# Expert choice of tiles 5 and 6 moved into the last tile, the last residual half in two pieces, signalled fillers, and the first experts' rows in three parts

### Which function is being tuned?

```python
xp = xp + jnp.concatenate([att, gm], axis=-1) @ w_out[l]
xp = xp + hier_moe(rmsnorm(xp, norm_ffn_g[l]), *moe_args)
...
def hier_moe(h, w_rg, b_rg, w_re, b_re, w_gate, w_up, w_down):
    g_logits = t @ w_rg + b_rg                     # 4 groups
    g_idx = argmax(g_logits); g_w = softmax(g_logits)[g_idx]
    e_sel = (t @ w_re + b_re)[g_idx]               # 8 experts of that group
    top_w, top_i = top_k(softmax(e_sel), 2)        # two experts, weights normed to sum 1
    ...
    for e in range(N_EXPERTS):                     # 32 experts
        hid = silu(t @ w_gate[e]) * (t @ w_up[e])  # 1024 -> 256
        y = y + combine[:, e:e + 1] * (hid @ w_down[e])
```

### What does the change do?

Tiles 5 and 6 (`T_A` to `T_B`) are chosen inside the last tile. The second half of the last residual is made, squared and transposed in quarters of 256 columns. The router of the last tile takes its chunks in four pairs. Fillers after the table's first part come in four groups, some behind a signal; those after the table come as 4 and, behind `s_idx`, 9 (before: 18), and the 7 ahead of the first expert are gone. The rows of experts 0 and 1 are transposed and split in parts of 2, 4 and 2 chunks, in three banks, and the first piece's low parts come after its high ones. ScalarE writes the table's columns ahead of loading the Silu table. The one-hots of tiles 0 to 4 are made one at a time and earlier.

```diff
+T_B = T - 2
+        FIRST_ROWS = ((0, 2, psT[0]), (2, 6, psT[1]), (6, DC, psG))
+        HALF_ROWS = ((0, 4, psT[0]), (4, DC, psT[1]))
+        def in_thirds(e):
+            return isinstance(e, int) and e < 2
+        def row_parts(e):
+            return 2 * e + (min(e, 2) if isinstance(e, int) else 2)
...
@@ TensorE: last tile
-                    out_chunks(t, h, range(2, 4))
+                    out_chunks(t, h, range(2, 3))
                     route_sum(t - 1)
+                    out_chunks(t, h, range(3, 4))
...
-                    route(t, range(0, DC // 2))
+                    route(t, range(0, 2))
+                    t_h_mid()
+                    route(t, range(2, 4))
                     t_h_high()
-                    route(t, range(DC // 2, DC))
+                    route(t, range(4, 6))
+                    route(t, range(6, DC))
...
             table_part(psZ[0], 0, T_A, True, False)
-            keep_busy(11)
+            keep_busy(4)
+            pe.wait_ge(s_ra, 5)
+            keep_busy(2)
+            pe.wait_ge(s_ra, 6)
+            keep_busy(2)
             pe.wait_ge(s_rv, 4)
...
             counts(psO, T_A, T, False, T - T_A + 1).then_inc(s_rp, 1)
+            keep_busy(3)
...
             table_part(psZ[0], T_A, T, False, True, (1,)).then_inc(s_rp, 1)
-            keep_busy(18)
+            keep_busy(4)
+            pe.wait_ge(s_idx, 3)
+            keep_busy(9)
...
@@ TensorE: gate and up of experts 0 and 1
+                    if first and p == 0:
+                        for c in range(2):
+                            nc.tensor.matmul(psZ[z][:], xg_hi[:, c, :], wg_hi[p][:, :, c, :], start=(c == 0), stop=False)
+                            nc.tensor.matmul(psZ[z][:], xg_hi[:, c, :], wg_lo[k][:, :, c, :], start=False, stop=False)
+                        pe.wait_ge(s_gTv, row_parts(e) + 1)
+                        for c in range(2):
+                            last = nc.tensor.matmul(psZ[z][:], xg_lo[:, c, :], wg_hi[p][:, :, c, :], start=False, stop=False)
+                        n = 6
+                    else:
+                        if first and p == 1:
+                            pe.wait_ge(s_gTa, row_parts(e) + 2)
+                            pe.wait_ge(s_gTv, row_parts(e) + 2)
...
             first_g(0, 0)
-            keep_busy(7)
...
@@ ScalarE
-            choice_first(T_A, T, 2)
-            choice_second(T_A, T, 2)
-            nc.scalar.activation(small[:, 5:6], small[:, 3:4], ACT.Silu)
+            choice_first(T_A, T, 4)
+            choice_second(T_A, T, 4)
             act.wait_ge(s_rv, 4)
             columns(T_A, T)
+            nc.scalar.activation(small[:, 5:6], small[:, 3:4], ACT.Silu)
...
-                copy(xg_hi[:, 0:4, :].rearrange("p c t -> p (c t)"), psT[0][:]).then_inc(s_gTa, 1)
-                act.wait_ge(s_gTp, 2 * e + 2)
-                copy(xg_hi[:, 4:DC, :].rearrange("p c t -> p (c t)"), psT[1][:]).then_inc(s_gTa, 1)
+                for n, (a, b, bank_) in enumerate(FIRST_ROWS if in_thirds(e) else HALF_ROWS):
+                    act.wait_ge(s_gTp, row_parts(e) + n + 1)
+                    copy(xg_hi[:, a:b, :].rearrange("p c t -> p (c t)"), bank_[:, 0:(b - a) * P]).then_inc(s_gTa, 1)
...
@@ VectorE: last tile
                 if last:
+                    one_hot(0, T_A, 1, s_rv)
                     residual(t, 0)
+                    pairs_out(t - 1)
                     gain_mult(0)
-                    pairs_out(t - 1)
+                    logits_out(t - 1)
+                    dve.wait_ge(s_lgo, 2 * T_B)
+                    choose_group(T_A, T_B)
                     sample_columns()
-                    logits_out(t - 1)
-                    one_hots(0, T_A, s_rv)
+                    choose_experts(T_A, T_B)
                     logits_out(T_P)
                     h_sample()
-                residual(t, 1)
+                if not last:
+                    residual(t, 1)
                 if last:
+                    residual_quarter(0)
+                    residual_quarter(1)
+                    square_quarter()
                     h_high()
                     gain_mult(1)
+                    gain_mult(2)
                     logits_out(t)
...
-            choose_group(T_A, T)
-            choose_experts(T_A, T).then_inc(s_rv, 1)
+            choose_group(T_B, T)
+            choose_experts(T_B, T).then_inc(s_rv, 1)
...
@@ GpSimd: normaliser of the last tile
-            rsqrt(small[:, 9 + T_P:10 + T_P], small[:, 6:7], small[:, 8:9], s_r2, extra=small[:, 7:8])
+            link(ptt(small[:, 6:7], small[:, 6:7], small[:, 7:8], ALU.add))
+            pool.wait_ge(s_x1, 2 * T_P + 2)
+            rsqrt(small[:, 9 + T_P:10 + T_P], small[:, 6:7], small[:, 8:9], s_r2, extra=small[:, 9:10])
```

More of the change, by code:

```diff
@@ L779, in _ @@
             sp.wait_ge(s_dn, NE - 3)
-            sp.wait_ge(s_gTp, 2 * NE - 2)
+            sp.wait_ge(s_gTp, row_parts(NE - 1))
             for i in range(T):
@@ L1070, in sample_out @@
                 for j in range(NG // 2):
-                    last = nc.tensor.transpose(psS[:, 512 + j * N_SAMPLE:512 + (j + 1) * N_SAMPLE],
+                    last = nc.tensor.transpose(psS[:, 768 + j * N_SAMPLE:768 + (j + 1) * N_SAMPLE],
                                                vg_t[0:N_SAMPLE, j * P:(j + 1) * P], ident[0:N_SAMPLE, 0:N_SAMPLE])
@@ L1177, in t_h_low, with t_h_mid, t_h_high @@
                 transposes(lambda j: x1(T_P - 1)[:, j * P:(j + 1) * P], 4, psT[1]).then_inc(s_hTp, 1)
-            def t_h_high():
+            def t_h_mid():
                 pe.wait_ge(s_x1, 2 * T_P)
                 pe.wait_ge(s_lgo, 2 * T_P - 1)
-                transposes(lambda j: x1(T_P - 1)[:, (4 + j) * P:(5 + j) * P], 2, psT[0])
+                transposes(lambda j: x1(T_P - 1)[:, (4 + j) * P:(5 + j) * P], 2, psT[0]).then_inc(s_hTp, 1)
+            def t_h_high():
+                pe.wait_ge(s_x1, 2 * T_P + 1)
                 pe.wait_ge(s_hTa, T_P)
@@ L1191, in route @@
                         pe.wait_ge(s_lgo, 2 * t)
-                    else:
+                    elif chunks[0] == 4:
                         pe.wait_ge(s_hTa, T_P + 1)
+                    elif chunks[0] == 6:
                         pe.wait_ge(s_hTv, T_P + 1)
@@ L1344, in gate_up_split @@
                     pe.wait_ge(s_wgl, N_PIECE * e + p + 1)
[L1345 to L1352, removed]
+                    first = in_thirds(e)
+                    if p == (3 if first else 2):
+                        pe.wait_ge(s_gTa, row_parts(e + 1))
+                        pe.wait_ge(s_gTv, row_parts(e + 1))
+                    if first and p == 0:
[10 more added lines that the diff above has]
+                            pe.wait_ge(s_gTv, row_parts(e) + 2)
+                        for c in range(2 * p, 2 * p + 2):
+                            for a, w in ((xg_hi, wg_hi[p][:, :, c % 2, :]), (xg_lo, wg_hi[p][:, :, c % 2, :]),
+                                         (xg_hi, wg_lo[k][:, :, c, :])):
+                                last = nc.tensor.matmul(psZ[z][:], a[:, c, :], w, start=(n == 0), stop=(n == 3 * DC - 1))
+                                n += 1
                     last.then_inc(s_gp if p < N_PIECE - 1 else s_gu, 1)
@@ L1386, in first_g @@
                 if not (isinstance(e, int) and e == 0):
-                    pe.wait_ge(s_gTa, 2 * e)
-                    pe.wait_ge(s_gTv, 2 * e)
-                t_g(k, s_gTp)
+                    pe.wait_ge(s_gTa, row_parts(e))
+                    pe.wait_ge(s_gTv, row_parts(e))
+                if in_thirds(e):
+                    for a, b, bank_ in FIRST_ROWS:
+                        transposes(lambda j: xg[k][:, (a + j) * P:(a + j + 1) * P], b - a, bank_).then_inc(s_gTp, 1)
+                else:
+                    t_g(k, s_gTp)
             def last_d(e, k, halves=(0, 1)):
@@ L1401, in stage4 @@
                 b = k % 2
-                pe.wait_ge(s_gTa, 2 * e + 1)
-                pe.wait_ge(s_gTv, 2 * e + 1)
+                pe.wait_ge(s_gTa, row_parts(e) + 1)
+                if not in_thirds(e):
+                    pe.wait_ge(s_gTv, row_parts(e) + 1)
                 pe.wait_ge(s_wg[k], (e - k + 4) * 8)
@@ L1660, in sample_exps, with square_part @@
                 nc.scalar.activation(st[0:64, 43:44], st[0:64, 41:42], ACT.Exp).then_inc(s_sa, 1)
-            def square_half(h):
-                act.wait_ge(s_x1, 2 * T_P - 1 + h)
-                if h == 0:
+            def square_part(n):
+                act.wait_ge(s_x1, 2 * T_P - 1 + n)
+                if n == 0:
                     act.wait_ge(s_sq2, T_P)
-                nc.scalar.activation(junk2[:, 512 * h:512 * (h + 1)], x1(T_P - 1)[:, 512 * h:512 * (h + 1)], ACT.Square,
-                                     scale=D ** -0.5, accum_out=small[:, 6 + h:7 + h]).then_inc(s_sq2, 1)
+                d, to = ((slice(0, 512), 6), (slice(512, 768), 7))[n]
+                nc.scalar.activation(junk2[:, d], x1(T_P - 1)[:, d], ACT.Square, scale=D ** -0.5,
```

(71 more changed lines are left out.)

### What does the profiler show before the change?

How to read it: one execution, slowest core, us unless ns; L and a number is a source line. 1 busy time by engine, 2 the same in 40 slices (tenths; PEclk the granted TensorE clock), 3 DMA queues, 4 the chain that set the end, 5 groups by cost and what they waited for, 6 DMA issues and landing times.

```text
span 718.1 us, 11970 instructions
## 1 busy us (share of the span) xinstructions
PE 695.5 (97%) x3840; PEld 544.9 (76%) x3840; DVE 554.2 (77%) x872; ACT 451.9 (63%) x712; POOL 153.0 (21%) x156
## 2 busy tenths in 40 slices
PE   7999999999999999999979999999999999999995
PEld 3777877887777677767768888888888888888842
DVE  4775776866868885364766999999999999999867
ACT  6645355364455642223235888988898888898745
POOL 1010010110110311000014233333333333331114
PEclk9999999999999999999999999999999999999998
DMA  9994830330311636646438999999999999998758
GB/s 348 267 310 102 182 88 14 74 88 0 88 60 67 237 116 236 237 149 184 119 138 331 414 410 399 396 385 388 391 391 387 386 400 387 372 411 323 275 185 354
DMA packets 80922, 181.10 MB, mean 252 GB/s; under 512 B 41720, under 2 KB 45984, under 8 KB 72696
## 3 DMA queue, kind: packets, MB, share of 16 engines
q1 hardware_dynamic: 71384, 163.12, 62.9%
q0 software_dynamic: 9216, 16.93, 6.2%
q10 hardware_dynamic: 288, 0.62, 0.3%
HBM read 162.89 MB, written 34.39 MB: 275 GB/s over the span
## 4 chain that ended last, share of the span: by engine, by line
PE 55%; DVE 2%; DMA 2%; issue 1%; ACT 0%; POOL 0%; SPq 0%; POOLq 0%; DVEq 0%; ACTq 0%
PE psZ L1351 25%; PE psS L1378 12%; PE psZ L1081 8%; PE psT L820 4%; DMA yy<-y_d 1%; PE psOG L820 1%; PE psZ L1298 1%; PE psOG L1206 1%; PE psS L1063 1%; PE psT L1169 0%; PE psZ L1369 0%; DMA y_d<-y_t,idx_dst 0%; PE psS L1028 0%; DVE mT_lo L2075 0%; PE psOG L1455 0%
## 5 line engine op out<-in xcount | busy, mean ns | idle before, releaser
L2325 DVE TENSOR_TENSOR wg_lo<-wg,wg_hi 128x1024 fp32r<-128x1024 f32 x128 | 150.6, 1216 | 3.0 <-ACT wg_hi L1487 2.9
L1487 ACT ACTIVATE wg_hi<-wg 128x1024 fp32r<-128x1024 f32 x128 | 128.7, 1061 | 5.1 <-PE psZ L1351 2.7
L1351 PE MATMUL psZ<-wg_hi,xg_hi 128*128 128x512 f32 x256 | 103.0, 402 | 0.6 <-ACT xg_hi L1487 0.6
L1351 PE MATMUL psZ<-wg_hi,xg_lo 128*128 128x512 f32 x256 | 100.6, 393 | 0.0
L1351 PE MATMUL psZ<-wg_lo,xg_hi 128*128 128x512 f32 x256 | 100.5, 393 | 0.0
L890 PE MATMUL psZ<-wi_hi,xT_hi 128*128 128x512 f32 (+1 forms) x240 | 90.0, 375 | 0.7 <-DVE wi_lo L1919 0.7
L2701 POOL DMA_INDIRECT y_d<-y_t,idx_dst x32 | 48.6, 1519 | 189.0 <-ACT y_t L1487 189.0
L2506 DVE TENSOR_TENSOR wd_lo<-wd,wd_hi 128x2048 fp32r<-128x2048 f32 x31 | 71.1, 2292 | 21.4 <-ACT wd_hi L1487 21.4
L890 PE MATMUL psZ<-wi_lo,xT_hi 128*128 128x512 f32 (+1 forms) x240 | 87.3, 364 | 0.0
L890 PE MATMUL psZ<-wi_hi,xT_lo 128*128 128x512 f32 (+1 forms) x240 | 87.3, 364 | 0.0
L2697 POOL DMA_INDIRECT xg<-h_d,idx_src x32 | 58.5, 1827 | 24.5 <-issue 15.0
(11 more groups left out here) (341 smaller groups left out, 1344.5 us busy)
## 6 DMA issues: line engine op xcount, KB each, us to landing
wg<-w_gate SPq DMA_DIRECT2D x32, 1024.0 KB, 9.9
wg<-w_up SPq DMA_DIRECT2D x32, 1024.0 KB, 16.7
wd<-w_down SPq DMA_DIRECT2D x32, 1024.0 KB, 11.5
y_d<-wo_stage SPq DMA_DIRECT2D x1, 4608.0 KB
wi_raw<-w_in SPq DMA_DIRECT2D x4, 1024.0 KB, 14.5
x_t<-x_rows SPq DMA_DIRECT2D x8, 512.0 KB, 4.1
mix_d<-mix_t SPq DMA_DIRECT2D x8, 512.0 KB, 3.0
m_t<-mix_d SPq DMA_DIRECT2D x8, 512.0 KB, 3.7
```

The source lines that it names most:

```text
L1351: last = nc.tensor.matmul(psZ[z][:], a[:, c, :], w, start=(n == 0), stop=(n == 3 * DC - 1))
L1487: return nc.scalar.activation(out, in_, ACT.Copy)
L2325: tt(wg_lo[k][:, :, c, :], wg[k][:, :, c, :], wg_hi[p][:].bitcast(F32), ALU.subtract).then_inc(s_wgl, 1)
```

### How long did it take before?

| | |
|---|---|
| median of 3 runs | 720.35 us (720.07 to 720.62) |
| profiled execution, its own time | 719.84 us |
| its span in the profile | 718.1 us |
| TensorE (PE) busy | 695.5 us, 97% |
| VectorE (DVE) busy | 554.2 us, 77% |
| ScalarE (ACT) busy | 451.9 us, 63% |
| GpSimd (POOL) busy | 153.0 us, 21% |
| mean granted TensorE clock | 0.994 of full speed |

### Faster or slower?

Run time went down by 0.56%.

The changed kernel takes 715.4 us in the median of 5 runs (715.04 to 717.04), the kernel before 720.07 us beside it (718.61 to 720.62). The ratio over all runs is 0.9944, 95% interval 0.993 to 0.9958: 4.0 us less, between 3.0 and 5.0 (the medians are 4.7 us apart). The profiled executions' spans are 713.7 and 718.1 us.

A forecast was written before the change was run, and what follows sets the result against it. A chain of short dependent instructions from last residual to first expert was taken to set the end, TensorE mostly idle; 0.5 + 0.9 + 0.4 - 0.4 + 1.4 + 0.4 = 3.2 us gave 717.2 us, between 715.6 and 719.3.

The forecast's parts named there:

- Residual to logits: Last residual to router logits: VectorE releases the half in two pieces, two router chunks stay behind the last copy; 0.5 us gained.
- Choice of two tiles instead of four behind the logits: Between logits and counts on VectorE: two tiles are done earlier, so the groups of four instructions halve; 0.9 us gained.
- The feared overrun: Choosing tiles 5 and 6 overruns its VectorE slot and delays the last residual by 1.5 us; part of slower case, 0.07.
- Clock at the table: Table matmuls, which ran at clock 0.50 with TensorE mostly idle: fillers behind signals should save 0.4 us.
- The earlier gather meeting weight loads: Gather of the first expert's rows: issued earlier, it meets weight loads still under way; 0.4 us deducted.
- First expert: After the transposes: no seven fillers holding TensorE 1.56 us, a start on two chunks' high parts; 1.4 us gained.
- Second expert: Second expert's start: it had waited 0.60 us for the whole first copy; 0.4 us gained.
- The slower case that was feared: Choice delays last residual 1.5 us; shorter fillers leave first expert at half clock, losing 3 us: about 721.5 us; slower 0.07.

### Why the sum was nearly right though three of its steps were not

The main cause of the gain is the shorter chain from the last residual to the first expert's matmuls. Its two largest pieces are the first expert's start, 0.91 instead of 2.41 us after the transposes begin, and the choice of experts, 3.52 instead of 4.49 us from the logits to the counts. With the parts of the experts' rows alone the kernel was 2.4 us faster than before, with everything but them 1.6 us; the whole is 4.0 us faster. So, as far as intervals of about 1 us either way tell, the two halves add up, and both lie on the path. The forecast was 717.2 us (715.6 to 719.3), 3.2 us less than before; the median of 715.4 us lies 0.2 us below that range. On the 720.35 us that the forecast started from, the measured ratio gives 716.3 us, inside it.

Point by point:

- Residual to logits, forecast 0.5 us: 0.37. The last router matmuls, the gain products on VectorE and GpSimd's normaliser now end within half a microsecond of each other.
- Choice of two tiles instead of four behind the logits, forecast 0.9 us: 0.97. With the choice put back to the end the stretch took 4.48 us again. The feared overrun did not come: the last residual still waited 0.74 us for TensorE. The Trainium skill ("Perfetto Trace Analysis", Optimizing Scalar/DVE Operations) says that breaking up instructions may let work finish sooner where Vector is not saturated but causes bubbles on other engines; this trace agrees, with 0.97 us.
- Clock at the table, forecast 0.4 us from the signalled fillers: this step failed, in its size and in what it rests on. The stretch from the counts to the list gained 0.16 us, and not by the fillers alone: the kernel before with only the rows' parts, whose fillers are the old ones, had 3.28 us, while the changed kernel with the choice put back to the end and the new fillers had 3.43. It goes by whether the clock falls ahead of the table's matmuls or behind them. In the four kernels that ran the table at full clock the stretch took 3.27 or 3.28 us; in three that ran it at half, 3.43 or 3.44; without any filler, at half throughout, 3.61.
- The earlier gather meeting weight loads, forecast 0.4 us lost: this step failed too, as nothing was lost. The weight loads ran to about 378.6 us, under the gather issued at 375.89, and it reached the transposes in 3.60 us, before in 3.72.
- First expert, forecast 1.4 us: 1.50. The size is right, the reason only in part. The forecast took it that the seven fillers held TensorE for 1.56 us. But the kernel before also waits, ahead of its first expert's first matmul, for VectorE's low part of the first half of the rows. That took 0.69 us from 383.14 us (the first of the two in the first line below the list), so it was ready at 383.83, and the matmul started at 384.23. An estimate from these rows: the fillers alone held it for 0.3 to 0.4 us, and the other 1.1 us come from starting on two chunks' high parts. No run takes the two apart.
- Second expert, forecast 0.4 us: this step failed. It starts 0.82 us sooner, but 0.66 us is given back behind it. The start gained more than the 0.60 us that the forecast read as a wait for the high parts' copy. That copy was over by 391.1 us; what was ready last was again the low part of the first half, at 391.88 us (0.69 us from 391.19, second line below the list), and the matmul started at 391.98. What the forecast left out is the join behind it. The first expert's down product needs the low part of its down weights (`wd_lo`), which VectorE finishes 8.1 us after the first expert's end with the parts or without them; the wait for it costs 0.43 of the 0.66 us. With parts for the first expert alone, the stretch from the first expert's first matmul to the last down product was only 0.2 us longer.

The low parts of the first and the second expert's rows in the kernel before, two halves to a line:

```profile
383.14 1.29 DVE L2495 TENSOR_TENSOR xg_lo<-psT,xg_hi 128x512 fp32r<-128x512 f32 x2 [2.38 <-ACT xg_hi L1487]
...
391.19 1.29 DVE L2495 TENSOR_TENSOR xg_lo<-psT,xg_hi 128x512 fp32r<-128x512 f32 x2 [0.30 <-ACT xg_hi L1487]
```

The terms that missed cancel (0.24 us less from the clock and 0.24 from the second expert, against a loss of 0.4 that did not come), and the sum of the stretches is 3.2 us, as forecast. That the sum is met so closely is luck. The profiled executions differ by 1.2 us more. Of that, 0.72 us is in the first 300 us, where nothing is changed and which took 299.37 to 300.62 us over the traces of the eight kernels timed here; 0.47 us is behind the last expert, where they took 33.85 to 34.65 us. That these two are chance is inferred from this spread, not tested. The comparison's 4.0 us has an interval of 3.0 to 5.0 us and fits the stretches.

The slower case that was feared, an overrun of 1.5 us and a first expert at half clock that loses 3 us (the two on top of 717.2 make 721.7 us, not the 721.5 stated), was not met, but its second part is real. The new fillers leave TensorE idle for 1.49 us before the transposes and the clock stays at 1.00; without any filler the clock was at half from 370.2 us until 387.3, and the kernel lost about 2.8 us of its 4.0. The Trainium skill ("TensorE: Matmul & The Clock Gate", Wait — 56ns, not 53.3ns?) gives 426.7 ns from start to start of matmuls with 512 columns at 1.2 GHz and 215.7 ns at 2.4 GHz; the first expert's ran at 0.43 us without fillers, while the clock was at half, and at 0.23 us with them, so the trace agrees at the lower level and is about 0.015 us longer at the higher.

### What carries over to other kernels?

Where a chain of small dependent steps ends in a full engine, most of what is cut from the chain comes off the end: here the second expert's first matmul came 3.9 us sooner after the last residual, and the last down product 3.2. A later step made to start sooner is worth only what its next join lets through; look at which engine feeds that join before counting it (0.82 us at the second expert's start was worth 0.2). Size fillers by what follows: those ahead of the gather's landing were worth some 2.8 us here, but seven behind it ran past the point where the first expert's input was ready (383.83 us, with the matmul at 384.23). And where an instruction waits for several things, look up when each was ready before naming the one that held it.

### What did the runs show of the hardware?

In the kernel without fillers TensorE idled from about 368.8 us, and the granted clock fell from 1.00 to 0.50 at 370.2 us. It came back only at 387.3 us, when the first expert's transposes and matmuls had run at half for 5.9 us. In the kernel before it fell at 375.4 us and came back at 378.9 us, after the table and fillers had run at half from 375.7 us. In the changed kernel the clock stayed at 1.00 through an idle stretch of 1.49 us. Half clock cost the table's stretch, from the counts to the list, 0.16 us, and the first expert 1.9 us (7.60 for 5.68, the clock coming back before its end).

The indirect gather of the first expert's rows took 3.6 to 4.7 us from issue to the transposes over the eight traces; in the kernel with the rows' parts alone 0.5 us of its 4.2 were a wait behind fillers. The table load on ScalarE took 1.28 us and the instruction that needed it started 1.29 us after the load's start (372.57 and 373.86 us in the changed kernel).
